# Eight cores, hybrid decoder layer: placement of the SSD chain's steps beside the q, k, v projections

**Profiler page.** The page is one execution under the profiler, slowest core; times in us unless marked ns, Lnnn a source line. Parts: engine busy times, 40 slices in busy tenths (PEclk is TensorE's granted clock), DMA queues, the critical chain, the costliest instruction groups (busy, mean ns, idle before and its releaser), DMA issues.

```text
span 2730.4 us, 44918 instructions; the slowest of 8 cores (2696.6 to 2730.4 us)
## 1 busy us (share of the span) xinstructions
PE 2554.2 (94%) x16597; PEld 1588.0 (58%) x16597; DVE 1431.5 (52%) x1924; ACT 1050.9 (38%) x2215; POOL 155.8 (6%) x299
## 2 busy tenths in 40 slices
PE   7999999999788999999887999999999999999996
PEld 6666556555555555555555565666666666666663
DVE  6783667500367657212655235777788866511115
ACT  3440445443455554354443235555433323200001
POOL 1000000000000000000000000000000000000000
PEclk9999999999999999999999999999999999999998
DMA  9652754389634354898876887988999943344445
GB/s 245 142 125 49 165 101 100 68 219 222 134 79 89 78 118 97 196 254 199 202 196 171 203 202 180 194 198 195 193 196 199 192 92 57 89 93 96 96 82 167
DMA packets 145512, 407.79 MB, mean 149 GB/s; under 512 B 35968, under 2 KB 59528, under 8 KB 137210
## 3 DMA queue, kind: packets, MB, share of 16 engines
q0 software_dynamic: 42192, 152.49, 36.5%
q1 hardware_dynamic: 92450, 233.52, 27.6%
q10 hardware_dynamic: 10656, 18.91, 2.1%
HBM read 461.80 MB, written 95.54 MB: 204 GB/s over the span
## 4 chain that ended last, share of the span: by engine, by line
PE 78%; DVE 8%; DMA 7%; ACT 3%; issue 3%; SPq 2%; ACTq 0%; DVEq 0%
PE ps L571 38%; PE ps L582 13%; PE ps L1133 12%; DVE arena L1576 4%; PE ps L835 3%; DVE arena L1579 3%; PE ps L1002 3%; DMA zsp<-arena 2%; DMA arena<-xfull 1%; SPq L2291 1%; PE ps L556 1%; SPq L2289 1%; PE ps L909 1%; PE ps L1149 1%; PE ps L891 1%
## 5 line engine op out<-in xcount | busy, mean ns | idle before, releaser
L571 PE MATMUL ps<-arena 128*128 128x344 bf16 (+3 forms) x6816 | 1124.3, 325 | 6.5 <-DVE arena L1576 5.1
L571 PEld LDWEIGHTS ps<-arena 128*128 128x128 bf16 x6816 | 664.4, 98 | 428.9 <-issue 10.5
L582 PE MATMUL ps<-arena 128*114 128x512 bf16 (+2 forms) x2208 | 505.6, 381 | 14.1 <-ACT arena L1429 6.5
L1579 DVE SCALAR_TENSOR_TENSOR arena<-arena,pps 128x1190 f32<-128x1190 f32 (+4 forms) x341 | 442.4, 1309 | 145.1 <-ACT arena L1538 51.1
L1576 DVE TENSOR_TENSOR arena<-arena 128x128 bf16<-128x128 f32 (+18 forms) x366 | 310.0, 870 | 200.2 <-ACT arena L1383 61.0
L582 PEld LDWEIGHTS ps<-arena 128*114 128x114 bf16 (+2 forms) x2208 | 278.3, 130 | 195.8 <-issue 21.6
L1576 DVE TENSOR_TENSOR arena<-arena,ps 128x384 f32<-128x384 f32 (+4 forms) x201 | 159.1, 810 | 372.0 <-PE ps L1133 235.9
L1133 PE MATMUL ps<-arena 128*128 128x384 bf16 x1980 | 321.9, 326 | 0.0
L1576 DVE TENSOR_TENSOR arena<-ps,arena 128x1032 f32<-128x1032 f32 (+7 forms) x257 | 199.3, 805 | 203.3 <-PE ps L571 84.4
L2202 POOL DMA_DIRECT2D arena<-wu x290 | 153.7, 531 | 2517.5 <-PE ps L571 1049.6
L1133 PEld LDWEIGHTS ps<-arena 128*128 128x128 bf16 x1980 | 193.7, 98 | 128.0
(11 more groups left out here) (251 smaller groups left out, 1990.0 us busy)
## 6 DMA issues: line engine op xcount, KB each, us to landing
arena<-wu POOLq DMA_DIRECT2D x290, 512.0 KB, 7.0
arena<-st_ssd SPq DMA_DIRECT2D x16, 1024.0 KB, 9.7
arena<-st_C SPq DMA_DIRECT2D x16, 1024.0 KB, 10.2
arena<-st_S SPq DMA_DIRECT2D x32, 512.0 KB, 7.4
s_ssd<-arena SPq DMA_DIRECT2D x32, 512.0 KB, 6.7
arena<-st_C SPq DMA_DIRECT2D x32, 512.0 KB, 6.9
s_C<-arena SPq DMA_DIRECT2D x32, 512.0 KB, 6.3
arena<-xres SPq DMA_DIRECT2D x16, 577.0 KB, 11.8
```

Source lines behind the costliest of these rows:

```text
L571: m = e.matmul(bank(b0 + si)[:, 0:n], lhsT=w[:, kc * 128:kc * 128 + 128], rhs=src[:, kc, o:o + n], start=kc == 0, stop=kc == KC - 1)
L582: m = e.matmul(out[0:L, :], lhsT=src[:, kc, off:off + L], rhs=w[:, (kc % 4) * 512:(kc % 4) * 512 + 512], start=kc == 0, stop=kc == KC - 1)
L1579: return e.scalar_tensor_tensor(out=out, in0=a, scalar=s, in1=b, op0=op0, op1=op1).then_inc(s_dve, dve(*ev))
```

**Old kernel.**

- time, median of 3 runs: 2737.91 us
- the profiled execution's own time: 2732.01 us
- its span, slowest core (core 0): 2730.4 us
- spans of the eight cores: 2696.6 to 2730.4 us
- granted TensorE clock, mean by core: 0.981 to 0.990
- PE busy, core 0: 2554.2 us (94%)
- VectorE busy: 1431.5 us (52%)
- ScalarE busy: 1050.9 us (38%)
- DMA: mean 149 GB/s over the span
- chain that ended last, by engine: PE 78%, DVE 8%, DMA 7%, ACT 3%, issue 3%

**Task.**

```python
z, xBC, dt_raw, q, k, v, i_raw, f_raw, o_raw = jnp.split(rmsnorm(h) @ w_in, IN_SPLITS, axis=-1)
...
def step(S, inp):                                        # ssd_scan, one chunk of L tokens
    xc, dtc, Bc, Cc = inp
    cum = jnp.cumsum(dtc * Ag, axis=1)
    seg = cum[:, :, None] - cum[:, None, :]
    decay = jnp.exp(jnp.where(causal[None, :, :, None, None], seg, -jnp.inf))
    CB = jnp.einsum('btgn,bsgn->btsg', Cc, Bc)
    y = jnp.einsum('btsg,btsge,bsge,bsgep->btgep', CB, decay, dtc, xc)
    y = y + jnp.einsum('btgn,bgepn,btge->btgep', Cc, S, jnp.exp(cum))
    tail = jnp.exp(cum[:, -1:] - cum) * dtc
    S = S * jnp.exp(cum[:, -1])[..., None, None] + jnp.einsum('bsgn,bsge,bsgep->bgepn', Bc, tail, xc)
    return S, y
...
y_ssd = y_ssd + ssd_D[:, None] * xs
y_ssd = rmsnorm(y_ssd * silu(z), ssd_norm_w)
```

**Modification.** In the SSD chain beside q, k, v: a rest goes ahead of `py` 4; the rest after the two `xt` goes between them; the two `yt` get a rest between them in place of the one ahead of them; the rest after `bt` stays in the last chunk as well. The multiplication of the state by its decay (`S_dec`, VectorE, 128 x 1024 for each half) goes from `b` 2 and `b` 5 of a chunk to `b` 0 and `b` 1, which stand at the end of the preceding chunk. In memory, the norm weight `snw` comes to lie right behind the staging buffers, so that ScalarE at the start of the stage waits only for the stores of staging buffers 0 and 1, VectorE for none, and SyncE loads `zs` for chunk 9 once the tiles of that chunk are stored and waits for the last stores only ahead of `snw`. The first two state buffers of the mLSTM (`CSb`) change places, and the load of the second waits for `ybf` of chunk 8.

```diff
@@ ssd_steps(c)
     st += [("b", c, 2)]
+    nxt = NEXTC.get(c)
+
+    def more(*s):
+        return [s] if nxt is not None else []
     for hq in range(8):
+        if hq == 4:
+            st.append(("rest",))
         st.append(("py", c, hq))
         if hq + 3 < 8:
             st.append(("b", c, hq + 3))
-    nxt = NEXTC.get(c)
-    if nxt is not None:
-        st += [("xt", nxt, 0), ("xt", nxt, 1), ("rest",)]
-    st += [("g", c), ("rest",)]
+    st += more("xt", nxt, 0) + [("rest",)] + more("xt", nxt, 1) + [("g", c), ("rest",)]
     if c != 9:
         st += [("su", c, 0), ("rest",), ("su", c, 1), ("rest",)]
-    if nxt is not None:
-        st += [("bt", nxt), ("rest",)]
-    st += [("gn", c), ("rest",), ("rest",)]
-    if nxt is not None:
-        st += [("b", nxt, 0), ("b", nxt, 1), ("rest",)]
-    st += [("yt", c, 0), ("yt", c, 1)]
-    return st
+    st += more("bt", nxt) + [("rest",), ("gn", c), ("rest",), ("rest",)]
+    st += more("b", nxt, 0) + more("b", nxt, 1)
+    return st + [("yt", c, 0), ("rest",), ("yt", c, 1)]
@@ memory of the stage: qst, then
+        snw = f4(2048)
         CBs = f4(256).rearrange("p (g t) -> p g t", g=2)
...
         zs = f4(2048)
-        snw = f4(2048)
@@ memory of the o stage
-        C0_AT = o_[0]
-        CSb0 = f4(2048)
         C1_AT = o_[0]
-        CSb = [CSb0, f4(2048), CSb2]
+        CSb1 = f4(2048)
+        C0_AT = o_[0]
+        CSb = [f4(2048), CSb1, CSb2]
@@ ScalarE, ahead of QKV_STEPS
-            for i in range(4):
+            for i in range(2):
                 e.wait_ge(s_zst[i], at["z_st", 36 + i])
@@ VectorE, ahead of QKV_STEPS
-            for i in range(4):
-                e.wait_ge(s_zst[i], at["z_st", 36 + i])
@@ VectorE, step b
-                    elif hq in (2, 5) and c != 9:
-                        hf = hq // 5
+                    elif hq in (0, 1) and c != 9:
+                        hf = hq
                         v = Sst[:, hf * 1024:hf * 1024 + 1024]
                         e.wait_ge(s_act, at["Sb", c, hf])
                         tt(h64(v), h64(v), dec[...], ALU.mult, "S_dec", c, hf)
@@ SyncE
-            for i in range(4):
-                e.wait_ge(s_zst[i], at["z_st", 36 + i])
             e.wait_ge(s_act, at["Sbs", 15, 1])
             e.wait_ge(s_pe, at["yis", 15, 1])
-            e.dma_start(out=snw, in_=snw_d.partition_broadcast(128)).then_inc(s_snw, n_snw("snw"))
...
+            e.wait_ge(s_zst[0], at["z_st", 20])
+            e.wait_ge(s_zst[2], at["z_st", 30])
             z_load(9)
+            for i in range(4):
+                e.wait_ge(s_zst[i], at["z_st", 36 + i])
+            e.dma_start(out=snw, in_=snw_d.partition_broadcast(128)).then_inc(s_snw, n_snw("snw"))
...
                 elif st == ("gn", 8):
                     e.wait_ge(s_act, at["ssqS", 8])
+                    e.wait_ge(s_dve, at["ybf", 8])
                     C_load(1)
-                    e.wait_ge(s_dve, at["ybf", 8])
```

More of the change, by code:

```diff
@@ L419, in build_nc @@
         ob = ob[4:] + ob[:4]
+        C1_AT = o_[0]
+        CSb1 = f4(2048)
         C0_AT = o_[0]
-        CSb0 = f4(2048)
-        C1_AT = o_[0]
-        CSb = [CSb0, f4(2048), CSb2]
+        CSb = [f4(2048), CSb1, CSb2]
         mnw = f4(2048)
```

**Forecast.** TensorE was taken to set the pace, so the gain is its removed gaps: 7 (seam) + 14 (py) + 7 (xt) - 3 (new waits) = 25 us, 2737.9 - 25 = 2713 us, range 2700 to 2733.

**Effect.** New time over old: 0.9952, so close to no change.

The changed kernel takes 2726.38 us (median of 10 runs) against 2732.82 us of the kernel before on the same chip; the ratio is 0.9952, 95% interval [0.9932, 0.9971], that is 13 us less.

What follows compares the result with a forecast made beforehand.

Steps and rivals of the forecast that it cites:

- the seam: Start of the stage: TensorE waits 8.2 us behind ScalarE's copy of CB; about 7 us expected back.
- new waits: S_dec at the end of the chunk delays the second product and perhaps the part from the state; 3 us taken back.
- The wait of `py` 4: Each chunk, waiting for the sum of y's first half: of 19.3 us in all py waits, 14 expected back.
- the new rest gives TensorE one more stretch of projection ahead of py 4: Ahead of `py` 4 in each chunk: extra projection, counted with S_dec's move (sum 1.2 us earlier) in the 14 us.
- The clock: Stage of q, k, v: denser TensorE work may lose a little clock; no size given.
- The second `xt`: It waits for the eviction of the first, 9.4 us in eight; a rest between them should hide 7.
- the part from the state: `yi` in the chain: perhaps delayed by S_dec's new place, within the 3 us of new waits.
- after the change only the stores of buffers 0 and 1 count: Start of the stage: fewer z stores to wait for, one issued two tiles earlier; about 7 of 8.2 us back.
- the exchange of the mLSTM buffers: mLSTM state buffers: should do nothing; the load waits a few us longer, with time to spare.

**Why the prediction was right in direction and too large in size.**

The prediction was 2713 us from 2737.9, a gain of 25 us: 14 at `py` 4 (`py` 0 to 7 are the products of a chunk's decay matrices with x, and `py` 4 waits for VectorE's sum of the first half of y), 7 at `xt` (two transposes, the second of which waited for the eviction of the first), 7 at the seam (the start of the stage), less 3 for new waits. Measured were 13 us (ratio 0.9952 [0.9932, 0.9971]). The main cause of the gain is the state decay that left VectorE's queue ahead of `py` 4: moved alone, in the kernel before, it gives 0.9942 [0.9924, 0.9961], and with the decay alone put back in the changed kernel 0.9991 [0.998, 1.0002] is left. The gain is about half of the forecast mainly because new waits took back almost 14 us, where 3 were forecast.

The table adds the parts of the change one after another: the decay moved, then the new rests as well, then the seam with its memory layout, which makes the changed kernel, and last SyncE's wait for the z stores moved behind the third q store. It gives TensorE's idle time just ahead of each kind of step, summed over the stage, in us, mean of the eight cores of one execution (sums are off by up to 0.1 by rounding).

| TensorE idle ahead of | before | decay moved | and rests | and seam | and SyncE's wait moved |
|---|---|---|---|---|---|
| `py` 4, ten chunks | 19.4 | 9.1 | 6.6 | 6.4 | 6.4 |
| `py` 7 of the sample chunk | 0.9 | 0.8 | 1.0 | 5.9 | 1.0 |
| `py` 7 of the prompt chunks | 3.0 | 4.4 | 5.4 | 5.0 | 5.0 |
| `yi` | 1.7 | 3.0 | 8.7 | 8.4 | 8.4 |
| `xt` | 9.7 | 10.2 | 5.5 | 5.5 | 5.5 |
| the first matmul behind ScalarE's copy of CB | 6.7 | 6.6 | 7.5 | 1.5 | 1.5 |
| all others | 9.0 | 9.3 | 7.4 | 7.2 | 7.2 |
| all idle time | 50.3 | 43.4 | 42.1 | 39.8 | 35.0 |
| stage | 405.0 | 395.1 | 392.9 | 390.4 | 384.0 |

**New waits, forecast 3 us.** This is the step that failed by most. The three waits that the prediction named did shrink by 22.4 us of the 28 forecast (13.0 at `py` 4, 4.2 at `xt`, 5.2 behind the copy of CB). But 13.7 us came back elsewhere: 6.7 at `yi`, 5.0 at `py` 7 of the sample chunk and 2.0 at `py` 7 of the prompt chunks. What the others gave (1.8 us) and shorter matmuls (4.1 us) make up the rest of the 14.6.

**The wait of `py` 4, forecast 14 us.** The mechanism and the size were right: 13.0 us went. VectorE made the 1.2 us decay between the last product and the sum that `py` 4 waits for; without it 2.17 us became 1.04 beside q, k, and 1.39 became 0.25 beside v, and the decay alone makes about 10 of the 13 us. The decay alone shortens the stage by 9.9 us (405.0 to 395.1). The step "the new rest gives TensorE one more stretch of projection ahead of py 4" failed in five of the nine prompt chunks. Side steps are dealt out evenly, 343 over 176 half tiles before and 356 after, so a rest adds no projection; it moves the neighbours. In the other four two stretches stand there, but in chunk 2 `py` 4 still waited 0.99 us, since VectorE worked almost without a pause up to the end of the sum; only in the last two chunks, where 0.25 us were left, did the wait go. The rests took 2.5 us off the waits of `py` 4, 1.3 of them in the sample chunk.

**The clock, for which the prediction allowed a small loss.** It gave time back: 3.0 of the decay's 9.9 us are matmuls that took less time (TensorE busy 354.7 us in the stage before, 351.7 with the decay moved alone, 350.6 in the changed kernel). In the comparison with the decay moved alone these 3 us are all on cores 0 to 3; with the decay put back in the changed kernel, TensorE's busy time went up again on every core, from 350.6 to 354.7 us in the mean. In the kernels with the decay in its old place, about half of the waits of over 2 us at `py` 4 had a stretch of lowered granted clock behind them (eight matmuls 2.79 us instead of 1.49); in the changed kernel, where `py` 4 waits 1.2 us at most, none had. The Trainium skill ("TensorE: Matmul & The Clock Gate", section "HAM oscillation — how this bites in real kernels") describes a kernel in which TensorE waits 3 to 5 us for a DMA and the matmuls behind each wait start at the lower clock. This case agrees in kind, with 0.50 behind a wait of 3.18 us, and it shows the same behind a shorter wait, 0.53 behind 2.17 us.

**The second `xt`, forecast 7 us.** It gained 4.2 us, and the same rests cost 5.7 us at `yi` (3.0 to 8.7): in four chunks both `yi` now fall between the same two stretches, and the second waits 1.65 us for VectorE to empty the bank of the first. The rests alone change nothing in the time: 1.0006 [0.9987, 1.0025]. The prediction named the part from the state, `yi`, as a place of new waits, but on account of the decay, which costs only 1.3 us there.

**The seam, forecast 7 us.** ScalarE's wait for the z stores did go. The forecast started from core 0, where TensorE stood 8.2 us behind it, the most of the eight (5.2 to 8.2, mean 6.7); 5.2 of the 6.7 went, and 5.0 us of new waits came at `py` 7 of the sample chunk. The time from the start of the stage to the first `yi` fell from 43.9 to 40.7 us in the mean: by 7.0 us on four cores, and not at all (43.2 to 43.8) on the four others. The step that failed is "after the change only the stores of buffers 0 and 1 count". They count for ScalarE alone. SyncE still waited for all four ahead of the load of the norm weight, and the first q stores were behind that in its order; ScalarE's fourth eviction then waited 4 to 12 us for a staging buffer, and `py` 2.5 to 10. With only this wait moved behind the third q store the stretch is 34.3 us on all cores, the stage 384.0, and the ratio to the kernel before 0.9927 [0.9911, 0.9943]. With the whole seam put back the stage is 2.5 us longer than in the changed kernel.

**The sum.** Added one after another, in the mean of eight cores, the decay gives 9.9 us of the stage, the rests 2.2 and the seam 2.5, together 14.6; the time of the slowest core moved by 13. The shares depend on the order: taken out of the changed kernel, the decay is worth 11.5 us. The device times don't separate these kernels: with the decay moved alone the ratio is 0.9942, with the rests as well 0.9964, and with the seam 0.9952, and the three intervals overlap. That the total came out at half the forecast and no lower is partly luck, as the 4.1 us of shorter matmuls weren't in it. Why `py` 7 of the prompt chunks waits 2.0 us more stays open. That the exchange of the mLSTM buffers does nothing was not tried by itself; what comes behind the stage took 1614.0 us against 1614.7.

**What to carry to other kernels.**

Where TensorE waits for a sum on another engine, count what that engine does in order between its last input and the sum, and move out what isn't needed there; more work for TensorE ahead of the wait helps only if it is really added, and not dealt out of the same list. When places in such a list are changed, count the stretches between every pair of dependent steps, and not only at the wait that is to go: here `yi` lost what `xt` won. When a wait for stores is taken away on one engine, look for the same stores in the wait lists of the others, above all on the queue that issues the next stores: here the stall passed from SyncE over ScalarE and VectorE back to TensorE. A stage cut out on all cores (405.0 to 390.4 us, each core within about 5 us of its mean) tells more than spans that differ by 30 us among cores.

**What the runs showed of the hardware.**

A wait of 2.17 us between matmuls stood ahead of eight matmuls at a granted clock of 0.53 on one core; a wait of 2.19 us on another core was followed by 1.00. In the three kernels with the decay in its old place, 63 of 120 waits of over 2 us at `py` 4 had a mean clock under 0.9 in the 2.6 us behind them, and none of the 72 stretches behind `py` 4 in the changed kernel had, where it waits 1.2 us at most. Whether the shorter waits around each also matter was not tried. The last z store took 14.07 us from issue to landing on one core of the changed kernel, in a stretch in which weight loads, a 1 MB load of zs and the stores ran together; with the load of zs behind the stores SyncE waited for them 9.8 to 12.6 us instead of 11.2 to 16.5. The Trainium skill ("DMA: Bandwidth & Descriptors", section "Issuing engines are not separate DMA queues") says that transfers of different issuing engines run on the same 16 DMA engines and interleave. The shorter waits for ScalarE's stores with SyncE's load behind them agree with it, though one execution of each kernel doesn't show the load to be the cause.
